# Partial sums of squares for four RMS norms moved from TensorE to VectorE and GpSimd

### What does this kernel compute?

```python
def _rmsnorm(x, w):
    xf = x.astype(jnp.float32)
    y = xf * lax.rsqrt(jnp.mean(xf * xf, axis=-1, keepdims=True) + EPS)
    return y.astype(x.dtype) * w
...
# first_block
x = x + g_m * yl
x = x + g_f * _swiglu(_rmsnorm(x, norm_ffn_w[l]) * (1 + sc_f) + sh_f, ...)   # norm "out"
return _rmsnorm(x, final_norm_w)                                             # norm "down01"
...
# second_block
h_lat = modulate(rms_norm(x, norm_mix_g[l]), sh_m, sc_m)                     # norm "n2"
h_ctx = modulate(rms_norm(y, norm_mix_g[l]), csh_m, csc_m)                   # norm "c2"
...
x = x + gt_m * (jnp.concatenate([hg_lat, at_lat], axis=-1) @ w_out[l])
x = x + gt_f * swiglu(modulate(rms_norm(x, norm_ffn_g[l]), sh_f, sc_f), ...) # norm "out2b"
```

### Which lines change?

For "out", "down01", "n2" and "out2b", VectorE adds the squares of tiles 1 to 11 into that of tile 0, one add for each tile. TensorE then multiplies the ones with that sum and with the squares of tiles 12 to 15: 5 matmuls for 16. For "c2", GpSimd folds each 128x1024 square to 128x256 by two adds, and TensorE does one matmul for each, 4 for 16. The sums of tile 0 have buffers of their own.

```diff
+ADDED = 11
...
+    sums = {"out": Buf(sum_out, None, f2), "out2b": Buf(way_sc[0][:, 0, 0:T], None, ("fence", 8))}
+    for n, name in enumerate(("down01", "n2")):
+        sums[name] = Buf(F[0]["tp"][n].t, None, ("ffn_v", "hid", 0, FT - 1))
...
 # GpSimd, ctx2
+                if n in (1, 3, 5, 7):
+                    i = n // 2
+                    sq = S.buf("sq", "c2", i)
+                    g.wait_ge(*at("sq_a", "c2", i))
+                    e.tensor_tensor(sq[:, 0:512], sq[:, 0:512], sq[:, 512:PIECE], ALU.add).then_inc(*up("sum_p", "c2", 2, i))
+                    g.wait_ge(*at("sum_p", "c2", 2, i))
+                    e.tensor_tensor(sq[:, 0:T], sq[:, 0:T], sq[:, T:512], ALU.add).then_inc(*up("sum_p", "c2", i))
...
 # TensorE
-        def rms_sum(bank, sq, name, i, n, of=16):
-            if i == 0:
+        def rms_sum(bank, name, i):
+            if i <= ADDED:
+                return
+            ps = bank.t[:, 0:T]
+            if i == ADDED + 1:
                 S.claim(bank, "rms", name)
                 S.free("rms", name, by=("norm_v", "var") if name == "n2" else ("norm_a", name))
-                g.wait_ge(*S.freed("rms", name))
-            g.wait_ge(*at("cst_in"), *at("sq_a", name, i))
-            mm(S.buf("rms", name)[:, 0:n], ones, sq(S.buf("sq", name, i)), i == 0, i == of - 1).then_inc(*up("rms_pe", name, i))
+                g.wait_ge(*S.freed("rms", name), *at("cst_in"), *at("sum_v", name, ADDED))
+                mm(ps, ones, S.buf("sq", name, 0), True, False).then_inc(*up("rms_pe", name, 0))
+            g.wait_ge(*at("sq_a", name, i))
+            mm(ps, ones, S.buf("sq", name, i), False, i == 15).then_inc(*up("rms_pe", name, i))
             S.free("sq", name, i, by=("rms_pe", name, i))
...
 # TensorE, ctx2
-                g.wait_ge(*at("sq_a", "c2", i))
-                for k in range(4):
-                    ins = mm(S.buf("rms", "c2")[:, 0:T], ones, S.buf("sq", "c2", i)[:, k * T:(k + 1) * T], i + k == 0, i + k == 6)
-                ins.then_inc(*up("rms_pe", "c2", i))
+                g.wait_ge(*at("sum_p", "c2", i))
+                mm(S.buf("rms", "c2")[:, 0:T], ones, S.buf("sq", "c2", i)[:, 0:T], i == 0, i == 3).then_inc(*up("rms_pe", "c2", i))
...
 # VectorE, ev_res, after the residual add of tile m
+            for name in {"out": ("out",), "down01": ("down01", "n2"), "out2b": ("out2b",)}.get(stage, ()):
+                i = m - 1
+                if 0 < i <= ADDED:
+                    total = S.buf("sq", name, 0)
+                    g.wait_ge(*at("sq_a", name, i), *(at("sum_v", name, i - 1) if i > 1 else at("sq_a", name, 0)))
+                    tt(total, total, S.buf("sq", name, i), ALU.add).then_inc(*up("sum_v", name, i))
+                    S.free("sq", name, i, by=("sum_v", name, i))
```

More of the change, by code:

```diff
@@ L594 @@
         "rc_in rs_in am_in stored zero hi lo used pool_mm ada_pe ada_sum rms_pe mods_pe tr_pe dt_pe ssd_pe pf_pe hg_pe at_pe "
-        "init_v ada_v mod_v start_v conv_v dt_v ssd_v pf_v merge_v res_v norm_v ffn_v hg_v at_v mat_v "
+        "sum_p sum_v init_v ada_v mod_v start_v conv_v dt_v ssd_v pf_v merge_v res_v norm_v ffn_v hg_v at_v mat_v "
         "silu_a start_a sq_a conv_a tok_a dt_a ssd_a z_a pf_a gate_a norm_a ffn_a val_a hg_a at_a").split()
@@ L704, in program @@
     merged = carve3(16, T)
+    sum_out = carve(T)
     leave()
@@ L883, in mm @@
             return e.matmul(o, l, r, start=start, stop=stop)
-        def rms_sum(bank, sq, name, i, n, of=16):
-            if i == 0:
+        def rms_sum(bank, name, i):
[3 more added lines that the diff above has]
+            if i == ADDED + 1:
                 S.claim(bank, "rms", name)
                 S.free("rms", name, by=("norm_v", "var") if name == "n2" else ("norm_a", name))
-                g.wait_ge(*S.freed("rms", name))
-            g.wait_ge(*at("cst_in"), *at("sq_a", name, i))
-            mm(S.buf("rms", name)[:, 0:n], ones, sq(S.buf("sq", name, i)), i == 0, i == of - 1).then_inc(*up("rms_pe", name, i))
+                g.wait_ge(*S.freed("rms", name), *at("cst_in"), *at("sum_v", name, ADDED))
+                mm(ps, ones, S.buf("sq", name, 0), True, False).then_inc(*up("rms_pe", name, 0))
+            g.wait_ge(*at("sq_a", name, i))
+            mm(ps, ones, S.buf("sq", name, i), False, i == 15).then_inc(*up("rms_pe", name, i))
             S.free("sq", name, i, by=("rms_pe", name, i))
-        wide = lambda n: lambda b: b[:, 0:n]
         def ada(c, k):
@@ L1205, in ev_res @@
                 for i in ([m - 1] if m else []) + ([15] if m == 15 and stage != "down01" else []):
-                    rms_sum(banks[7], wide(T), stage, i, T)
+                    rms_sum(banks[7], stage, i)
                     if stage == "down01":
-                        rms_sum(banks[5], wide(T), "n2", i, T)
+                        rms_sum(banks[5], "n2", i)
         def ctx2(_):
@@ L1217, in ctx2 @@
                     g.wait_ge(*S.freed("rms", "c2"), *at("cst_in"))
-                g.wait_ge(*at("sq_a", "c2", i))
-                for k in range(4):
-                    ins = mm(S.buf("rms", "c2")[:, 0:T], ones, S.buf("sq", "c2", i)[:, k * T:(k + 1) * T], i + k == 0, i + k == 6)
-                ins.then_inc(*up("rms_pe", "c2", i))
+                g.wait_ge(*at("sum_p", "c2", i))
+                mm(S.buf("rms", "c2")[:, 0:T], ones, S.buf("sq", "c2", i)[:, 0:T], i == 0, i == 3).then_inc(*up("rms_pe", "c2", i))
                 S.free("sq", "c2", i, by=("rms_pe", "c2", i))
         def norm2(_):
-            rms_sum(banks[7], wide(T), "down01", 15, T)
-            rms_sum(banks[5], wide(T), "n2", 15, T)
+            rms_sum(banks[7], "down01", 15)
+            rms_sum(banks[5], "n2", 15)
             yield
@@ L1327, in square @@
         def square(ring, name, i, x, n, scale=1.0):
-            S.take(ring, "sq", name, i)
+            if i == 0 and name in sums:
+                S.claim(sums[name], "sq", name, i)
+            else:
+                S.take(ring, "sq", name, i)
             g.wait_ge(*S.freed("sq", name, i))
```

### Where does the old version spend its time?

The page is one execution under the profiler, slowest core; times in us unless marked ns, Lnnn a source line. Parts: engine busy times, 40 slices in busy tenths (PEclk is TensorE's granted clock), DMA queues, the critical chain, the costliest instruction groups (busy, mean ns, idle before and its releaser), DMA issues. The chain is left out here.

```text
span 3570.1 us, 59053 instructions
## 1 busy us (share of the span) xinstructions
PE 3438.3 (96%) x25176; PEld 3196.5 (90%) x25176; DVE 2375.5 (67%) x3028; ACT 1540.5 (43%) x2174; POOL 180.1 (5%) x342
## 2 busy tenths in 40 slices
PE   7889999899999999999999999999988999999999
PEld 3477788699999989999999989999887899999999
DVE  6876666456777776688776566766696666445544
ACT  2244545434333344433433444555454444334443
POOL 0000000000001000000000001001000000000000
PEclk8999999999999999999999999999999999999999
DMA  7632223467888767777777556556552577655555
GB/s 286 239 113 77 83 95 130 165 217 269 273 282 280 240 225 263 263 258 257 251 244 231 169 165 225 193 172 205 183 178 98 193 254 258 179 187 185 188 182 174
DMA packets 199702, 725.64 MB, mean 203 GB/s; under 512 B 22160, under 2 KB 22416, under 8 KB 198928
## 3 DMA queue, kind: packets, MB, share of 16 engines
q1 hardware_dynamic: 150912, 540.71, 44.8%
q0 software_dynamic: 47808, 176.18, 15.5%
q10 hardware_dynamic: 720, 4.98, 0.4%
HBM read 719.69 MB, written 2.10 MB: 202 GB/s over the span
## 5 line engine op out<-in xcount | busy, mean ns | idle before, releaser
L883 PE MATMUL ps<-hT,whi 128*128 128x256 f32 (+1 forms) x11360 | 2201.4, 294 | 0.0
L883 PEld LDWEIGHTS ps<-hT,whi 128*128 128x128 f32 x11360 | 1795.8, 189 | 58.1 <-issue 6.5
L883 PE MATMUL ps<-hT,wlo 128*128 128x256 f32 (+1 forms) x5680 | 1708.6, 301 | 57.4 <-DVE wlo L1800 22.2
L1800 DVE TENSOR_TENSOR wlo<-raw,whi 128x1024 fp32r<-128x1024 f32 (+1 forms) x978 | 1176.8, 1207 | 820.7 <-ACT whi L1373 819.7
L1373 ACT ACTIVATE whi<-raw 128x1024 fp32r<-128x1024 f32 (+1 forms) x978 | 1016.3, 1042 | 946.7 <-PE ps L883 937.0
L883 PEld LDWEIGHTS ps<-hT,wlo 128*128 128x128 f32 x5680 | 1075.9, 189 | 115.1 <-issue 76.6
L883 PE MATMUL ps<-t,whi 128*128 128x256 f32 x3136 | 568.5, 282 | 0.0
L1731 DVE SCALAR_TENSOR_TENSOR t<-t,misc 128x1024 f32<-128x1024 f32 (+2 forms) x504 | 550.1, 1119 | 19.5 <-DMA t<-in_w_mod 15.0
L883 PEld LDWEIGHTS ps<-t,whi 128*128 128x128 f32 x3136 | 487.2, 190 | 0.4
L883 PE MATMUL ps<-t,wlo 128*128 128x256 f32 x1568 | 448.2, 286 | 3.8 <-DVE wlo L1800 3.8
L883 PEld LDWEIGHTS ps<-t,wlo 128*128 128x128 f32 x1568 | 294.8, 188 | 4.8 <-DVE wlo L1800 4.2
(11 more groups left out here) (220 smaller groups left out, 1560.1 us busy)
## 6 DMA issues: line engine op xcount, KB each, us to landing
raw<-in_w_in_s SPq DMA_DIRECT2D x250, 512.0 KB, 4.6
t<-in_w_mod POOLq DMA_DIRECT2D x192, 512.0 KB, 4.9
raw<-in_w_ffn_gu SPq DMA_DIRECT2D x176, 512.0 KB, 5.1
raw<-in_w_gu SPq DMA_DIRECT2D x176, 512.0 KB, 4.4
t<-in_w_ada POOLq DMA_DIRECT2D x128, 512.0 KB, 5.3
t<-in_w_ada_s SPq DMA_DIRECT2D x64, 512.0 KB, 4.5
raw<-in_w_out SPq DMA_DIRECT2D x64, 512.0 KB, 4.4
raw<-in_w_ffn_down SPq DMA_DIRECT2D x64, 512.0 KB, 4.2
```

Of the source, the lines that this page charges most:

```text
L883: return e.matmul(o, l, r, start=start, stop=stop)
L1800: tt(lo[:, 0:n], S.buf("raw", p)[:, 0:n], hi[:, 0:n].bitcast(F32), ALU.subtract).then_inc(*up("lo", p))
```

### What were the times without the change?

| | before |
|---|---|
| time, median of 3 runs | 3573.88 us (3573.77 to 3575.22) |
| time of the profiled execution | 3571.92 us |
| its span | 3570.1 us |
| granted TensorE clock, mean | 0.984 |
| PE busy | 3438.3 us (96%) |
| PEld busy | 3196.5 us (90%) |
| DVE busy | 2375.5 us (67%) |
| ACT busy | 1540.5 us (43%) |
| POOL busy | 180.1 us (5%) |
| mean DMA rate | 203 GB/s |
| PE share of the chain that ended last | 35% |

### What was predicted before the run?

The prediction took TensorE to bound the kernel where the change acts. From 3573.9 us it took off 24.6 us for matmuls and added 2 us for delays: 3551 us, range 3545 to 3563 us.

### Faster or slower?

Change in run time: -0.47%.

The kernel takes 3554.49 us (median of 4 runs, 3553.08 to 3556.39) where it took 3573.82 us (4 runs): 19.3 us less, a ratio of 0.9953 with a 95% interval of 0.9941 to 0.9966 (the quotient of the two medians, 0.9946, lies within it). The profiled execution took 3556.39 us, with a span of 3554.6 us and a granted clock of 0.983.

What follows compares the result with a forecast made beforehand.

Steps and rivals of the forecast that it cites:

- TensorE bounds the kernel there, and a matmul with the ones costs 0.44 us of its stream: In "out" and "down01" TensorE is busy 98.49 of 100 and 146.19 of 150 us; starts 0.79 us apart instead of 0.35.
- 56 of them, 24.6 us, should come off the end, since all stand in the stream: Matmuls with the ones removed: 44 in "out", "down01", "n2", "out2b" and 12 in "c2", at 0.44 us each, saving 24.6 us.
- 2 us off for delayed low parts and restarts: VectorE also makes the low parts TensorE waits for; delayed splits and restarts were expected to give back 2 us.
- VectorE keeps up with 18.6 us of adds, GpSimd's folds come in time: VectorE's 44 adds at 422 ns fit beside its low parts; GpSimd folds "c2" a background step ahead, causing no wait.
- The rival of the prediction: Adds delay low parts, 1 us on each of 33 tiles, folds late 8 us: 3590 us; slower by over 0.2%: chance 0.05.

### Why the prediction held, and which term was mis-sized

The main cause of the outcome: 56 float32 matmuls of 0.43 us, which did no more than add up squares, left TensorE's stream, which bounded the stages that they stood in. With these matmuls put back and all the new adds kept, the kernel took 3575.67 us beside 3575.54 us of the kernel before; without them, 3556.11 us on the same chip. In what follows, the high and the low part are the two parts into which ScalarE and then VectorE split each piece of the weights for TensorE.

- *TensorE bounds the kernel there, and a matmul with the ones costs 0.44 us of its stream.* Right. The price came from the distance between the starts of matmuls, not from their durations in the trace (378 ns for each of two overlapping records). The Trainium skill, page "FP8 and Floating Point Precision", section "TensorE Precision Notes", says that true float32 takes four passes through the array. The trace agrees in kind: 0.43 us for 256 columns here, against 0.118 us for a 256-column matmul of the weight stream (a third of the 0.353 us for a block of three), 3.6 times as much, and not quite four.
- *56 of them, 24.6 us, should come off the end, since all stand in the stream.* The count was right (112 records less), but the end moved by 19.3 us only. A place in the stream is worth its time only while TensorE stays the slowest part of the stage. In the stage "out" it did (4.45 us gained of 4.7 counted). In "out2b" it did not (2.42 us of 4.7): the residual adds were 3.26 us apart before, as TensorE took, and 3.06 us after, where TensorE takes 2.82 us.
- *2 us off for delayed low parts and restarts.* This term was mis-sized, it was given to the wrong cause, and no row stood behind it: that it had the right sign, and brought the forecast nearer, was luck. What was given back is 4.5 us, and VectorE's adds had no part in it: with adds and folds left out, the kernel took 3557.16 us, no less than with them, and "out2b" 45.82 us for 45.83. It is a lap of two other engines: residual add on VectorE, its square on ScalarE, the next high part on ScalarE, its low part on VectorE, next residual add, 3.06 us in "out2b". ScalarE's order, the square ahead of the high part, closes the lap. With each square issued one tile later, the tile fell to 2.83 us, "out2b" and "down01" lost 2.3 and 2.4 us, and the kernel took 3551.59 us, 4.5 us less than the change beside it. 19.4 + 4.5 = 23.9 us is close to the 56 x 0.43 = 24.1 us counted. About 1.3 us of "down01" stays unexplained by it: 143.38 - 130.13 = 13.3 us, of 14.6 us counted. The granted clock within that stage was 0.97 with the squares issued later and 0.99 before the change, which could make a difference of that size; no run here shows that it did.
- *VectorE keeps up with 18.6 us of adds, GpSimd's folds come in time.* Right: 17.4 us of adds at 417 ns, and the kernel with matmuls back and adds kept shows their cost as 1.0002 times the time before (0.9993 to 1.0011), which is none. The rival of the prediction, low parts held up behind the adds until the time rises, did not happen: the adds fell into the time in which VectorE waited for ScalarE's high part, which shrank from 1.44 to 1.10 us.

The lap could be read in the trace of before: the first tiles of "out2b" were 3.06 us apart, where the later ones, at TensorE's pace, were 3.26 us apart. VectorE there:

```profile
2749.32 0.48 DVE L1731 SCALAR_TENSOR_TENSOR res<-ps,modv,res 128x256 f32<-128x256 f32 x1
2751.23 1.22 DVE L1800 TENSOR_TENSOR wlo<-raw,whi 128x1024 fp32r<-128x1024 f32 x1 [1.43 <-ACT whi L1373]
2752.37 0.48 DVE L1731 SCALAR_TENSOR_TENSOR res<-ps,modv,res 128x256 f32<-128x256 f32 x1
```

The second residual add follows the low part with no gap, so VectorE was behind TensorE in these tiles and they show the lap alone. VectorE was busy for only 26.10 us of the 49 us from 2749 to 2798, but its idle time was no slack in the lap, since it waited for ScalarE in it.

### What carries over to other kernels?

A matmul that only sums a tile over partitions in full float32 costs the matrix engine as much as several matmuls of its main stream (here 0.43 us against 0.118), and elementwise adds can take most of it over where another engine idles inside a wait. Before counting such a gain in full, add up the longest in-order lap of the other engines for one tile, here residual add, square, high part, low part: "out2b" fell to that lap, 3.06 us a tile, and no further. If the lap is longer than what the matrix engine is left with, look for a link that is there by issue order alone, as the square ahead of the high part was.

### What did the runs show of the hardware?

GpSimd and VectorE slowed one another. A fold of 128x256 took 0.74 us where VectorE was idle, and 1.60 us where it met a low part; GpSimd, after, in both stretches:

```profile
1952.12 0.74 POOL L877 TENSOR_TENSOR t<-t 128x256 f32<-128x256 f32 x1
...
1979.91 1.60 POOL L877 TENSOR_TENSOR t<-t 128x256 f32<-128x256 f32 x1
```

and VectorE's low parts, the first beside the folds (the fold of 128x512 ahead of the slow one ran from 1978.54 for 1.29 us), the next alone:

```profile
1979.43 1.48 DVE L1816 TENSOR_TENSOR wlo<-raw,whi 128x1024 fp32r<-128x1024 f32 x1 [0.94 <-ACT whi L1389]
1982.18 1.22 DVE L1816 TENSOR_TENSOR wlo<-raw,whi 128x1024 fp32r<-128x1024 f32 x1 [1.27 <-ACT whi L1389]
```

The low part took 1.48 us instead of 1.22. The Trainium skill, page "GPSIMD Engine Reference", section "1. Specifications", says that GpSimd's way to SBUF is shared with VectorE and contended for by VectorE instructions with two SBUF inputs; a low part is one, and these rows agree. It cost no time that shows: with adds and folds left out, "down01" took 132.48 us, with them 132.55.

The granted clock differs from one execution of the same kernel to the next at the same place. Ahead of "down01", TensorE twice does 16 matmuls of 128x1. The 8 us from about the start of the second sixteen on, in two executions of the kernel after the change (last columns: clock, DMA share, GB/s):

```profile
1925.40:1933.40 8.00, 7.94 (x55) 7.95 (x56) 1.82 (x4) 1.39 (x3) 0.00 (x0) 0.79 0.33 108
```

```profile
1926.00:1934.00 8.00, 7.92 (x41) 7.92 (x42) 1.41 (x3) 1.06 (x1) 0.00 (x0) 0.57 0.20 63
```

In the second, TensorE ran most of its window at the lower level, 1.2 GHz, with 41 matmul records against 55. The profiled spans before and after differ by 15.5 us where the medians differ by 19.3 us; whether such stretches are the reason, no run here shows.
